# Four more products with a zero block in the slots without a step, beside the attention of tiles 4 to 7

**Profile.** One profiled execution on the slowest core, in us unless ns is written; L12 is line 12 of the kernel. 1 busy time (PEld: TensorE's weight loads), 2 busy tenths in 40 slices (PEclk: granted clock), 3 DMA queues, 4 the chain that ended last, 5 costly groups with the idle time before them and its releaser, 6 DMA issues.

```text
span 3200.7 us, 33079 instructions
## 1 busy us (share of the span) xinstructions
PE 2421.6 (76%) x10304; PEld 1219.8 (38%) x10304; DVE 2148.0 (67%) x5776; ACT 837.2 (26%) x2617; POOL 2041.0 (64%) x2052
## 2 busy tenths in 40 slices
PE   8867889878898767766876688766986688875555
PEld 6655445534455423331333233332433233331111
DVE  2577555885558846587667867587667867587442
ACT  5323323333233333111331133111331133111111
POOL 0036776667766667666776677666776676767775
PEclk9979999988999889888998889887998799887789
DMA  9479999999999999999999999999999999999999
GB/s 324 134 257 356 363 405 392 388 365 394 365 400 386 359 390 409 407 405 400 407 405 401 393 405 399 406 405 400 399 395 405 407 397 365 407 406 385 409 409 339
DMA packets 388557, 1219.80 MB, mean 381 GB/s; under 512 B 43808, under 2 KB 84768, under 8 KB 388384
## 3 DMA queue, kind: packets, MB, share of 16 engines
q0 software_dynamic: 294912, 1073.87, 85.9%
q1 hardware_dynamic: 89056, 143.43, 12.5%
q10 hardware_dynamic: 4416, 0.40, 0.1%
HBM read 1209.68 MB, written 7.86 MB: 380 GB/s over the span
## 4 chain that ended last, share of the span: by engine, by line
PE 45%; DMA 17%; issue 15%; DVE 11%; POOL 10%; ACT 2%; SPq 0%; DVEq 0%; POOLq 0%; ACTq 0%
PE psum L902 20%; DMA big<-in_peer_v,big 10%; PE psum L733 7%; POOL big L667 5%; POOL big L678 5%; PE psum L777 4%; DMA big<-in_peer_u,big 4%; DVE big L1419 4%; PE psum L867 3%; PE psum L811 3%; PE psum L834 3%; DMA big<-in_w_in 3%; PE psum L793 2%; DVE big L1232 1%; DVE big L1342 0%
## 5 line engine op out<-in xcount | busy, mean ns | idle before, releaser
L902 PE MATMUL psum<-big 128*64 128x512 f32 x4096 | 1211.8, 719 | 611.2 <-issue 597.5
L667 POOL DMA_INDIRECT big<-in_peer_u,big x1024 | 1033.1, 1009 | 685.5 <-DVE big L1419 301.5
L678 POOL DMA_INDIRECT big<-in_peer_v,big x1024 | 1007.7, 984 | 462.2 <-issue 272.3
L1419 DVE CUSTOM_DVE_ANT_0 big<-big,psum 128x1024 f32<-128x1024 f32 x714 | 864.1, 1219 | 382.8 <-DMA big<-in_peer_u,big 378.1
L902 PEld LDWEIGHTS psum<-big 128*64 128x64 f32 x4096 | 312.6, 155 | 1227.3 <-issue 1215.0
L1048 ACT ACTIVATE big<-big 128x64 f32<-128x64 f32 x1024 | 293.9, 339 | 838.6 <-PE psum L902 838.3
L1419 DVE CUSTOM_DVE_ANT_0 big<-big 128x1024 f32<-128x1024 f32 x310 | 371.9, 1219 | 50.5 <-DMA big<-in_peer_u,big 48.9
L1232 DVE CUSTOM_DVE_ANT_0 big<-psum,big 128x512 f32<-128x512 f32 (+3 forms) x192 | 110.8, 577 | 276.4 <-PE psum L777 272.5
L867 PEld LDWEIGHTS psum<-big 128*128 128x128 f32 x2048 | 252.1, 200 | 90.5 <-issue 78.2
L867 PE MATMUL psum<-big 128*128 128x128 f32 x2048 | 269.9, 287 | 8.9 <-ACT big L1116 8.9
L733 PE MATMUL psum<-big 128*128 128x256 f32 x960 | 237.0, 399 | 19.7 <-DMA big<-in_w_in 19.0
(11 more groups left out here) (132 smaller groups left out, 1904.2 us busy)
## 6 DMA issues: line engine op xcount, KB each, us to landing
big<-in_w_peer_q SPq DMA_DIRECT2D x128, 512.0 KB, 8.7
big<-in_w_in SPq DMA_DIRECT2D x24, 1024.0 KB, 10.8
big<-in_peer_u,big POOLq DMA_INDIRECT x1024, 8.7
big<-in_peer_v,big POOLq DMA_INDIRECT x1024, 8.8
big<-in_w_in SPq DMA_DIRECT2D x48, 256.0 KB, 9.7
big<-in_w_out SPq DMA_DIRECT2D x2, 4096.0 KB, 22.9
big<-in_w_out SPq DMA_DIRECT2D x16, 512.0 KB, 7.7
V<-in_x SPq DMA_DIRECT2D x8, 512.0 KB, 12.2
```

The lines of the kernel that those rows point to most:

```text
L667: nc.gpsimd.indirect_dma_start(out=u_ring[:, g % RU, :], out_offset=None, in_=peer_u, in_offset=bass.IndirectOffsetOnAxis(ap=idx[:, t % 2, ...
L678: nc.gpsimd.indirect_dma_start(out=v_ring[:, g % RV, :], out_offset=None, in_=peer_v, in_offset=bass.IndirectOffsetOnAxis(ap=idx_v[:, t % ...
L902: last = nc.tensor.matmul(pAcc[half_rows(c), n, :], sel[:, (g + c) % RD, :], v_ring[:, (g + c) % RV, n * COLS:(n + 1) * COLS], start=False ...
L1419: v.tensor_tensor_reduce(out=row_, in0=row_, in1=hn_ps if g >= MOVE_PICK else hn[:, t % 2, :], scale=1.0, scalar=0.0, op0=ALU.mult, op1=AL ...
```

**Old kernel.**

| | before |
|---|---|
| median of 3 runs | 3199.97 us (3197.21 to 3203.18) |
| profiled execution, its own time | 3202.73 us |
| its span in the trace | 3200.7 us |
| TensorE matmul busy | 2421.6 us (76%) |
| VectorE busy | 2148.0 us (67%) |
| GpSimd busy | 2041.0 us (64%) |
| ScalarE busy | 837.2 us (26%) |
| mean granted TensorE clock | 0.88 |
| HBM read | 1209.68 MB; 380 GB/s read and written over the span |
| chain of waits, by engine | PE 45%, DMA 17%, issue 15%, DVE 11%, POOL 10%, ACT 2% |

**Reference program.**

```python
h = x
xn = rms_norm(h, attn_norm_g[l])
proj = xn @ w_in[l]
...
oa = dilated_mixture(qa, ka, va)          # 8 heads
ob = diff_attention(qb, kb, vb, lam)      # 4 heads of two softmax maps
...
h = h + jnp.concatenate([oa, ob], axis=-1) @ w_out[l]
hn = rms_norm(h, ffn_norm_g[l])
h = h + peer_layer(hn, w_peer_q[l], peer_sub_keys[l], peer_u[l], peer_v[l])

# peer_layer, for a chunk of positions:
u = u_table[ic]                                     # rows of 1024, gathered by index
act = gelu(einsum('cd,chkd->chk', xc, u)) * gc
v = v_table[ic]
out = einsum('chk,chkd->cd', act, v)
```

**Patch.** In the slots of tiles 4 to 7 that have no step and lie in the first half of the stage, `add_rows` is followed by four products. The weights are `ident[0:TOKS, TOKS:P]`, the 64x64 block of the identity right of its diagonal block, which is all zero; the moving data are the first 64 partitions and 512 columns of four rows of `KT`, the keys. They are added to the first 64 partitions of the two banks of `pAcc`, which stay as they are.

```diff
+            def add_zeros():
+
+                for n in range(4):
+                    nc.tensor.matmul(pAcc[0:TOKS, n % 2, 0:COLS], ident[0:TOKS, TOKS:P], KT[0:TOKS, n, 0:COLS],
+                                     start=False, stop=False, skip_group_check=True)
+
             def front(t, s, third):
                 if third == 0:
                     if s < MAPS:
@@ -949,6 +955,8 @@
                             g = v_pick(re, PAIR * r)
                             if g is not None:
                                 add_rows(g)
+                            if tf is not None and tf >= STRETCHED and k is None and s < SLOTS // 2:
+                                add_zeros()
                             u = product_at(e, s)
                             if u:
                                 project(u)
```

**Effect.** New time over old: 1.0087, so slower.

The kernel got slower: 3230.71 us median against 3200.01 us, a ratio of 1.0087 with a 95% interval of 1.0073 to 1.0100, so 28 us (23 to 32). One timed execution of 3482 us, at a lower granted clock than the rest, is left out of the ratio; the medians alone lie 31 us apart.

A forecast was written before the change was run, and what follows sets the result against it. Either the gathers or TensorE was taken to bound the kernel beside the attention. Tiles 7, 6, 5 and 4 gave 18.5, 13.5, 8.5 and 4 us, 44 us, less 8 us: 3236 us, range 3216 to 3252.

The forecast's parts named there:

- the products are exposed where TensorE is the limit: Beside late tiles' attention, TensorE catches up in slots without a step; tile 7 has no idle time: 18.5 us.
- the four products follow one another: In each changed slot, all four products go to the same half, so run in sequence: 3.7 us, 18.5 us per stage.
- The terms by tile: Loss in the stages of tiles 7, 6, 5 and 4: 18.5, 13.5, 8.5 and perhaps 4 us, 44 us together.
- what was taken off: 8 us less for each stage's first slot, where attention isn't yet full, and for a clock lifted by more work.
- The 4 us for tile 4: Beside tile 4, which is shorter, the new products cost perhaps 4 us.
- The strongest way to the other side: Products fill real waits, holding the clock full through the attention; cold stretches vanish: about 3193 us; chance of faster 0.05.
- lost gather time doesn't come back: Gathers fill the rest of each stage, so time they lose beside the attention stays lost; no separate size.

**Why the prediction was right, and which term was off.**

The forecast was 3236 us, 36 us more than before; 3230.71 us was measured, 28 us more. The main cause is the one that the forecast named: beside the attention of tiles 5, 6 and 7 TensorE has little or no time to spare, and the slots without a step are no holes but the time in which it catches up with the gathers. Before, TensorE was idle for 6.6, 3.3 and 0.6 of 50 us there, so that it set the pace fully beside tile 7 alone. Four products more in each such slot fill it to 50.0, 50.0 and 49.9 of 50 us at the full clock: now it sets the pace beside all three, and the gathers fall from 409, 396 and 397 GB/s to 365, 337 and 316.

- **That the products are exposed where TensorE is the limit: right.** With the products beside tile 7 alone the kernel took 15.4 us more (9 to 22); with as many beside tile 4 alone, where TensorE had been idle 19 of 100 us, 2.9 us (-0.6 to 6.4). Moved to later slots of the same stages, where the gathers set the pace at 405 GB/s, all 80 cost 5.4 us (1 to 10) in place of 28. So neither the products' number nor the banks that they add to make the loss.
- **That the four products follow one another, 3.7 us for a slot: right, 3.57 us measured.** They all write the same 64 partitions of the sums, and one product took 0.89 us for its 512 columns. Written to the two halves of the partitions in turn, four took 1.87 us and the loss was 4.8 us (1 to 8). The Trainium skill, TensorEngine Tiling (Array Packing), section "64×64 Mode (4 tiles)", gives partitions 0-63 and 64-127 of the sums to different tiles of the array, and its section "Key Properties" lets different tiles compute in parallel; the 1.87 against 3.57 us agree.
- **The terms by tile: each about 4 us too large.** The forecast put 18.5, 13.5, 8.5 and 4 us on tiles 7, 6, 5 and 4 and took off 8 us for the first of the five slots and for the clock. By the lag of the gathers (by how much later they started than in the kernel before, and how that grew over each attention) it was 14.4, 9.8, 4.2 and -0.2 us. The four differences add up to 16 us: what was taken off should have been twice as much. Each difference is about the length of one slot's products, 3.57 us, as if in every tile one slot's products had been taken up; that this is the first slot isn't shown. With the products beside tile 7 alone the lag grew by 17.4 us, nearly the whole 18.2 us of its five slots, and single figures are good to about 3 us. The 4 us for tile 4 had no row behind it in the forecast; none was measured.
- **The strongest way to the other side, that the products hold the clock at full and the time falls to 3193 us: its first half came, the second didn't.** The granted clock beside tile 4 rose from 0.90 to 0.96 over the same 100 us, and over the whole trace the other matmuls took 28.6 us less. But the 72.9 us of new products had first to be paid: in the two traces 28.6 us by the faster clock, 16.2 us out of idle time, and the remaining 28.1 us by the span. The clock had been low in stretches in which TensorE waited for the gathers (0.80 in 100 us with 26 us idle, in the later slots of tile 7's stage), and there more speed bought nothing: with the products moved to the later slots the other matmuls took 40.8 us less (2464.6 less 83.8 against 2421.6), and the kernel was still 5.4 us slower. Where TensorE was the limit, beside tile 7, the clock was 1.00 already. The Trainium skill, TensorE: Matmul & The Clock Gate, section "What's actually happening", has the two levels, 1.2 GHz as the default and 2.4 GHz once the engine has been busy; this case agrees: the same four products took 7.08 us at a granted clock of 0.50, soon after 5.21 us of idleness, and 3.64 us at 1.00 in a busy stretch.
- **That lost gather time doesn't come back: right.** Between the attentions of the late tiles the gathers go at 394 to 406 GB/s, against 395 to 407 in the kernel before, and from the end of tile 7's attention to the last gather the lag stayed between 26 and 29 us.

What stays open is where some microseconds of the variant that writes to the two halves in turn went: its lags add up to 11.9 us, while it was timed at 4.8 us (1 to 8).

**What to carry to other kernels.**

An idle-looking slot must be judged by the pace of the slots around it: if three slots together are as long as the engine's work in them, the empty one is its reserve, and work put there adds its full length. Before work is added to lift TensorE's clock, look at the clock in the stretch where TensorE sets the pace, not at the mean of the kernel (1.00 beside tile 7, 0.88 over the whole here): the lift bought nothing here, where the low clock stood beside waits for the gathers. If fillers are wanted, put them where another resource sets the pace, and let them write to the two halves of the partitions in turn, which halved their length here.

**What the runs showed of the hardware that had not been expected.**

A product with a 64x64 block of weights took 0.89 us over its 512 columns, though its weights were a quarter of 128x128 and all zero. Four products of the output projection, with 128x128 weights over as many columns, took 3.70 us in the kernel before, 0.93 us each:

```profile
2732.23 3.70 PE L834 MATMUL psum<-big 128*128 128x512 f32 x8
```

And at a granted clock of 0.50 the four new products took 7.08 us, more than the 5.1 us that the gathers of a slot take at 409 GB/s. Moved to five later slots in each of four stages, where the gathers were the limit, the 80 products took 83.8 us of TensorE, in three of the twenty slots wholly at that clock, and still the kernel took only 5.4 us (1 to 10) more in 3200.
